# Gate and up of a SwiGLU layer by seven block products instead of eight

### What is the reference?

```python
D_MODEL, BATCH, SEQ, D_FF = 2048, 8, 2048, 5632

def _swiglu(h, w_gate, w_up, w_down):
    return (jax.nn.silu(h @ w_gate) * (h @ w_up)) @ w_down
...
        mix_x = jnp.concatenate([pool_x, attn_x], axis=-1) @ w_out[layer]
...
        x = x + g_m[:, None] * mix_x
        hf = _rmsnorm(x, norm_ffn[layer]) * (1.0 + sc_f[:, None]) + sh_f[:, None]
        x = x + g_f[:, None] * _swiglu(hf, w_gate[layer], w_up[layer], w_down[layer])
    return _rmsnorm(x, final_norm)
```

### Which lines change?

The gate and up columns of a block are taken as two block rows of output, the 1,024 tokens as two block columns and the 2,048 channels as two halves, and the 2x2 block product is made by seven products of 8 matmuls (56 a block) in place of 64. Five sums of weight blocks (128x1024, bf16) are made for each block, one block ahead, and the seven products are combined by six tensor operations on PSUM and SBUF; two more make the SwiGLU products. All of these are on VectorE. Five sums of activation blocks are made once a pass. They stand in the other pass's columns of `CP` and `QT`, so the mixer's output for the second 1,024 tokens is stored to DRAM and loaded back before the second pass; a gate row that shared space with the weight sums is stored and loaded back as well. The first three blocks of each pass are computed as before; 82 blocks take the new form. The ring for gate and up has three slots in both passes.

```diff
+    cat_d = nc.dram_tensor("cat2", [2, 128, 8, 1024], BF16, kind="Internal").ap()
+    g0_d = nc.dram_tensor("g0row", [1, D], F32, kind="Internal").ap()
...
+                    if gi == 0:
+                        s.dma("pool", g0_d, GB.ap[0:1, 0, :], "g_gr", reads=[GB.k(0)], writes=["g0row"])
...
+        def cat_store(b_, part, j0, j1, q0, q1, grp):
+            s.dma("sp", cat_d[part][:, j0:j1, q0 - 1024:q1 - 1024], b_.ap[:, j0:j1, q0:q1], grp, reads=[b_.k((j0, j1), (q0, q1))], writes=[("cat2", part, j, q) for j in range(j0, j1) for q in range(q0, q1, 512)])
...
+            if si == 25 * 9 + 6:
+                cat_store(CP, 0, 0, 6, 1024, 2048, "g_cs0")
+                cat_store(QT, 1, 0, 8, 1024, 1536, "g_cs1")
...
+        SX = [Slot("X%d" % p, ["D2", "D3"], "g_r3_x%d" % p, rows=(QT, 0, 1024 * p)) for p in range(2)]
...
+                put("wo", k, [SA, SB, SC] if p == 0 else (SD[0:2] if k < 2 else [SA, SB] + SD))
+            gates.append(len(items3))
             for q in range(4):
                 for f in range(11):
-                    put("wgu", 11 * q + f, many)
+                    put("wgu", 11 * q + f, [SA, SB, SC])
                 for n in range(4):
-                    put("wd", 4 * q + n, [SX] if (q == 3 and n == 3) else [SA, SB])
+                    if (q, n) == (3, 3):
+                        gates.append(len(items3))
+                    put("wd", 4 * q + n, [SX[p]] if (q, n) == (3, 3) else [SA, SB])
...
+        TS = [buf(GB.off, [128, 3, 1024], BF16), None]
+
+        class Sums:
+            def __init__(self, c0):
+                self.c0, self.c1 = c0, 1024 - c0
+
+            def left(self, m):
+                c0, c1 = self.c0, self.c1
+                b_, lo = {1: (CP, c1), 2: (CP, c1 + 512), 3: (CP, c0), 4: (QT, c0 + 512), 5: (QT, c1), 6: (CP, c0 + 512), 7: (QT, c0)}[m]
+                return b_, lo
...
+            def rows(self, m, a, b, op, eng="dve"):
+
+                quarter = {"11": (CP, self.c0), "21": (CP, self.c0 + 512), "12": (QT, self.c0), "22": (QT, self.c0 + 512)}
+                ab, al = quarter[a]
+                bb, bl = quarter[b]
+                ob, ol = self.left(m)
+                for h in range(2):
+                    r = slice(4 * h, 4 * h + 4)
+                    s.op(eng, lambda e, r=r: e.tensor_tensor(out=ob.ap[:, r, ol:ol + 512], in0=ab.ap[:, r, al:al + 512], in1=bb.ap[:, r, bl:bl + 512], op=op),
+                         reads=[ab.k((4 * h, 4 * h + 4), (al, al + 512)), bb.k((4 * h, 4 * h + 4), (bl, bl + 512))], writes=[ob.k((4 * h, 4 * h + 4), (ol, ol + 512))])
...
+            def weights(self, slot, i):
+
+                def q(x):
+                    lo = {"11": 0, "21": 1024, "12": 2048, "22": 3072}[x]
+                    return slot.at(lo, 1024).rearrange("p (a b) -> p a b", a=8), slot.keys(lo, 1024)
+
+                def one(dst, a, b, op):
+                    (aa, ak), (ba, bk) = q(a), q(b)
+                    oa, ok = (self.sum_ap(i, dst), self.sum_k(i, dst)) if isinstance(dst, int) else q(dst)
+                    return lambda: s.op(SUM_ENG[dst], lambda e: e.tensor_tensor(out=oa, in0=aa, in1=ba, op=op), reads=[ak, bk], writes=[ok])
+
+                return [one(2, "21", "22", ALU.add), one("21", "21", "11", ALU.subtract), one(0, "11", "22", ALU.add),
+                        one(1, "11", "12", ALU.add), one("12", "12", "22", ALU.subtract)]
+
+            def product(self, m, slot, i, b, first):
+                lb, lo = self.left(m)
+                raw = {2: 0, 3: 2048, 4: 1024, 5: 3072}
+                if m in raw:
+                    def w(kc):
+                        return slot.at(raw[m] + kc * 128, 128)
+                    wk = slot.keys(raw[m], 1024)
+                else:
+                    v = {1: 0, 6: 1, 7: 2}[m]
+
+                    def w(kc):
+                        return self.sum_ap(i, v)[:, kc, :]
+                    wk = self.sum_k(i, v)
+                s.op("pe", [lambda e, kc=kc: e.matmul(bank(b), lhsT=w(kc), rhs=lb.ap[:, kc, lo:lo + 512], start=(first and kc == 0), stop=(kc == 7), skip_group_check=True) for kc in range(8)],
+                     reads=[wk, lb.k(None, (lo, lo + 512))], writes=[ps(b)])
+
+            def unit(self, fl, half, slot, i, ahead):
+
+                Y, Z, X, W = [4 * half + x for x in range(4)]
+                td, te, tg = sg[i], tmp3[0], tmp3[1]
+                ahead = list(ahead)
+
+                def fill(n):
+                    for _ in range(n):
+                        if ahead:
+                            ahead.pop(0)()
+
+                def tt(out, a, b, op):
+                    def of(x):
+                        return (bank(x), ps(x)) if isinstance(x, int) else ((x.ap, x.k()) if isinstance(x, Buf) else x)
+                    (oa, ok), (aa, ak), (ba, bk) = of(out), of(a), of(b)
+                    s.op("dve", lambda e: e.tensor_tensor(out=oa, in0=aa, in1=ba, op=op), reads=[ak, bk], writes=[ok])
+
+                self.product(4, slot, i, Y, True)
+                s.op("act", lambda e: e.activation(out=td.ap, in_=bank(Y), func=AF.Copy), reads=[ps(Y)], writes=[td.k()])
+                self.product(5, slot, i, Z, True)
+                tt(td, Z, td, ALU.subtract)
+                self.product(1, slot, i, X, True)
+                tt(te, X, td, ALU.subtract)
+                fill(2)
+                self.product(2, slot, i, Y, False)
+                s.op("act", lambda e: e.activation(out=tg.ap, in_=bank(Y), func=AF.Silu), reads=[ps(Y)], writes=[tg.k()])
+                self.product(3, slot, i, Z, False)
+                tt(te, Z, te, ALU.add)
+                tt(te, Y, te, ALU.subtract)
+                fill(1)
+                self.product(7, slot, i, X, False)
+                tt(td, X, td, ALU.subtract)
+                s.op("act", lambda e: e.activation(out=td.ap, in_=td.ap, func=AF.Silu), reads=[td.k()], writes=[td.k()])
+                fill(2)
+                self.product(6, slot, i, W, True)
+                tt((actT.ap[:, fl, 0:512], actT.k(fl, (0, 512))), Z, td, ALU.mult)
+                tt(te, W, te, ALU.subtract)
+                tt((actT.ap[:, fl, 512:1024], actT.k(fl, (512, 1024))), te, tg, ALU.mult)
+                fill(9)
...
+        SUM_ENG = {0: "dve", 1: "dve", 2: "dve", "21": "dve", "12": "dve"}
...
+        cat_store(CP, 0, 6, 8, 1024, 2048, "g_cs0")
+        cat_store(QT, 1, 0, 8, 1536, 2048, "g_cs1")
...
+            def ahead():
+
+                slot, i = ring3_take(), nu["i"] % 2
+                nu["i"] += 1
+                nxt["slot"], nxt["i"] = slot, i
+                return S.weights(slot, i)
...
-                    for i in range(3):
-                        gate_up(c0, i, 1, sl[i], kparts=((0, 8), (8, 12), (12, 16)) if i == 0 else ((0, 16),))
-                        ring3_done(sl[i])
+                    S.rows(5, "11", "12", ALU.add)
+                    gate_up(c0, 0, 1, sl[0], kparts=((0, 8), (8, 12), (12, 16)))
+                    ring3_done(sl[0])
+                    S.rows(1, "11", "22", ALU.add)
+                    gate_up(c0, 1, 1, sl[1])
+                    ring3_done(sl[1])
+                    S.rows(2, "21", "22", ALU.add)
+                    S.rows(7, "12", "22", ALU.subtract)
+                    gate_up(c0, 2, 1, sl[2])
+                    ring3_done(sl[2])
+                    for f in ahead():
+                        f()
+                    S.rows(6, "21", "11", ALU.subtract)
                     f0 = 3
                 for fl in range(f0, 11):
-                    slot = ring3_take()
-                    for st_ in range(2):
-                        gate_up(c0, fl, st_, slot)
+                    slot, i = nxt["slot"], nxt["i"]
+                    S.unit(fl, half, slot, i, ahead() if fl < 10 else [])
                     ring3_done(slot)
-                last = q == 3
+                    half = 1 - half
+                b0 = 4 * half
                 if last:
+                    s.dma("sp", GB.ap[:, 2, :], fn_d.partition_broadcast(128), "g_sm0", writes=[GB.k(2)])
                     if p == 0:
-                        s.dma("sp", GB.ap[:, 2, :], fn_d.partition_broadcast(128), "g_sm0", writes=[GB.k(2)])
-                    r3["gate"] = None
+                        s.dma("sp", GB.ap[:, 0, :], g0_d.partition_broadcast(128), "g_sm1", reads=["g0row"], writes=[GB.k(0)])
+                        for b_, part in ((CP, 0), (QT, 1)):
+                            s.dma("sp", b_.ap[:, :, 1024:2048], cat_d[part], "g_cs%d" % part, reads=[("cat2", part, j, q_) for j in range(8) for q_ in (1024, 1536)], writes=[b_.k(None, (1024, 2048))])
+                    r3["gate"] = gates.pop(0) if gates else None
                     ring3_load()
...
+                        down(t, n, (t + b0) % 8, slot, last, parts=((0, 10), (10, 11)) if n == 0 and t in (0, 4) else ((0, 11),))
+                        if n == 3 and t == 1:
+                            sums = ahead()
```

(70 more changed lines are left out.)

### What does the profiler show before the change?

The page is one execution under the profiler, slowest core; times in us unless marked ns, Lnnn a source line. Parts: engine busy times, 40 slices in busy tenths (PEclk is TensorE's granted clock), DMA queues, the critical chain, the costliest instruction groups (busy, mean ns, idle before and its releaser), DMA issues.

```text
span 2858.4 us, 39659 instructions; the slowest of 8 cores (2845.2 to 2858.4 us)
## 1 busy us (share of the span) xinstructions
PE 2712.9 (95%) x15252; PEld 1332.2 (47%) x15252; DVE 1064.2 (37%) x1756; ACT 721.7 (25%) x1235; POOL 166.5 (6%) x279
## 2 busy tenths in 40 slices
PE   2799989999999999999999999799999999999996
PEld 2354446666544444444444444344444444444443
DVE  2327668885341042133124116431051042033026
ACT  4323678889342000000000012141000000000012
POOL 1002320000000000000000000000000000000000
PEclk7799999999999999999999999899999999999998
DMA  9892128877433443334344349944256147228314
GB/s 214 203 182 40 31 76 253 287 272 212 113 71 65 80 76 74 74 69 86 74 76 80 74 85 186 224 72 74 41 83 106 36 73 121 50 43 136 65 37 142
DMA packets 56089, 311.26 MB, mean 109 GB/s; under 512 B 5184, under 2 KB 5728, under 8 KB 26720
## 3 DMA queue, kind: packets, MB, share of 16 engines
q0 software_dynamic: 40496, 205.71, 38.9%
q1 hardware_dynamic: 15408, 103.02, 10.7%
HBM read 475.58 MB, written 16.79 MB: 172 GB/s over the span
## 4 chain that ended last, share of the span: by engine, by line
PE 86%; DMA 5%; issue 3%; DVE 3%; ACT 2%; DVEq 0%; POOL 0%; ACTq 0%; another core or an unknown queue 0%; SPq 0%; POOLq 0%
PE ps L948 42%; PE ps L961 19%; PE ps L408 10%; PE ps L904 5%; PE ps L690 4%; PE ps L708 4%; DMA out<-arena 1%; DMA arena<-x 1%; DMA arena<-win 1%; ACT arena L362 1%; DMA arena<-wd 1%; DVE arena L885 1%; PE ps L377 1%; DVE arena L714 0%; PE ps L329 0%
## 5 line engine op out<-in xcount | busy, mean ns | idle before, releaser
L948 PE MATMUL ps<-arena 128*128 128x512 bf16 x5632 | 1218.2, 379 | 2.1 <-DVE arena L932 2.1
L948 PEld LDWEIGHTS ps<-arena 128*128 128x128 bf16 x5632 | 550.5, 98 | 664.6 <-issue 2.4
L961 PE MATMUL ps<-arena 128*128 128x512 bf16 x2816 | 610.9, 380 | 2.4 <-DMA arena<-wd 2.4
L957 DVE TENSOR_TENSOR arena<-ps,arena 128x512 bf16<-128x512 f32 x176 | 121.7, 691 | 1070.3 <-PE ps L948 1062.0
L956 ACT ACTIVATE arena<-ps 128x512 f32<-128x512 f32 x176 | 105.1, 597 | 1522.3 <-PE ps L948 1522.3
L961 PEld LDWEIGHTS ps<-arena 128*128 128x128 bf16 x2816 | 276.0, 98 | 336.1 <-issue 5.1
L885 DVE TENSOR_TENSOR arena<-ps,arena 128x512 f32<-128x512 f32 x320 | 220.9, 690 | 298.8 <-PE ps L961 216.3
L408 PE MATMUL ps<-arena 128*128 128x512 bf16 x1312 | 301.2, 388 | 5.8 <-DVE arena L394 5.8
L693 ACT ACTIVATE arena<-ps 128x1024 bf16<-128x1024 f32 x288 | 276.4, 1021 | 32.7 <-PE ps L690 28.1
L886 DVE TENSOR_TENSOR arena<-arena 128x512 f32<-128x512 f32 x320 | 221.6, 692 | 65.6 <-DMA arena<-x 32.1
L904 PE MATMUL ps<-arena 128*128 128x512 bf16 x1024 | 226.9, 384 | 16.1 <-DVE arena L885 16.1
(11 more groups left out here) (85 smaller groups left out, 973.8 us busy)
## 6 DMA issues: line engine op xcount, KB each, us to landing
arena<-wgu POOLq DMA_DIRECT2D x88, 1024.0 KB, 8.8
arena<-wadat SPq DMA_DIRECT2D x64, 1024.0 KB, 7.1
arena<-wd POOLq DMA_DIRECT2D x30, 1408.0 KB, 11.0
arena<-x POOLq DMA_DIRECT2D x16, 1024.0 KB, 19.4
arena<-wada POOLq DMA_DIRECT2D x8, 2048.0 KB, 32.3
arena<-x SPq DMA_DIRECT2D x16, 1024.0 KB, 10.0
arena<-wo POOLq DMA_DIRECT2D x16, 1024.0 KB, 19.0
out<-arena SPq DMA_DIRECT2D x15, 1024.0 KB, 5.2
```

The source lines that it names most:

```text
L948: s.op("pe", [lambda e, kc=kc, g_=g_, b=b: e.matmul(bank(b), lhsT=slot.at(g_ * 2048 + kc * 128, 128), rhs=cat_ap(kc, *cr), start=(kc == 0) ...
L957: s.op("dve", lambda e: e.tensor_tensor(out=actT.ap[:, fl, ar[0]:ar[1]], in0=bank(ub_), in1=sgb.ap, op=ALU.mult), reads=[ps(ub_), sgb.k()] ...
L961: s.op("pe", [lambda e, fl=fl: e.matmul(bank(b), lhsT=actT.ap[:, fl, t * 128:(t + 1) * 128], rhs=slot.at(fl * 512, 512), start=(fl == 0), ...
```

### What were the times without the change?

| | before |
|---|---|
| time, median of 3 | 2878.88 us (2878.41 to 2883.33) |
| profiled execution, span of the slowest core (other cores from 2845.2) | 2858.4 us |
| TensorE matmul busy | 2712.9 us (95%) |
| VectorE busy | 1064.2 us (37%) |
| ScalarE busy | 721.7 us (25%) |
| chain that ended last: TensorE / DMA / issue / VectorE | 86% / 5% / 3% / 3% |

### What was predicted before the run?

TensorE was taken as the bound where the change acts: 142 us of matmuls saved less 21 us given back make 121 us, for a forecast of 2758 us, range 2738 to 2805.

### What happened to the run time?

The kernel now needs 4.4% less time.

The changed kernel takes 2750.99 us (median) against 2878.64 us for the kernel before in the same runs: a ratio of 0.9558 with a 95% interval of 0.9527 to 0.9589, or 127.7 us less (the interval leaves 118 to 136 us). An execution is longer when some cores have a lower clock in it: a whole die in one of the four here (3093.2 us, which the ratio leaves out), or a pair of cores ahead of the changed part, as cores 6 and 7 in the profiled one, with 0.86 from 200 to 400 us where core 3 has 1.00. Cores 0 to 5 of that execution span 2715.6 to 2719.5 us, against 2845.2 to 2858.4 us on the eight cores before.

What follows compares the result with a forecast made beforehand.

Steps and rivals of the forecast that it cites:

- TensorE is the bound and stays it: Gate and up blocks: TensorE falls from 13.8 to 12.1 us a block; VectorE needs 10.0 us at the lower sum price.
- 656 x 0.216 = 142 us: Gate and up: 8 of 64 matmuls less in 82 blocks, 216 ns each, all on the path.
- Weight sums at 0.69 us, the lower bound: VectorE's five sums a block, 1024 bf16 elements each: lower price 0.69 us, twice the bf16 tensor_scalar's 347 ns.
- Weight loads do not bind: Gate and up weights: loads land in 8.8 us against some 17 us that three slots leave.
- 10 us given back where the sums begin: Where the first sums follow the last ordinary block: a loss of about 5 us a pass.
- 5 us given back to the stores and loads through DRAM: Loads of the stored mixer output join a stretch already at 0.90 DMA share: a loss of 5 us.
- 6 us given back to shorter groups: Gate and up matmuls: small waits between more and shorter groups lose 6 us.
- 21 us were set aside: Total loss taken off the 142 us for first sums, DRAM loads and shorter groups.
- the 121 us of the forecast: Whole kernel: predicted net gain, 142 - 21 = 121 us.
- The dearer price of a sum (1.22 us): Rival in gate and up blocks: VectorE binds at about 12.9 us a block, gain near 60 us; no separate chance given.
- a gap of 0.08 us for each operation: VectorE's need for a block: 13 hand-overs of about 0.08 us each, an estimate.

### Why was the prediction right?

The main cause: the change takes 656 matmuls of 128x512 from stretches in which TensorE is never idle. With that count alone taken from the kernel before (14 of 16 channel blocks in 82 column blocks, nothing else changed), core 3 needs 140.1 us less from its first output-projection matmul to the end; the changed kernel needs 132.2 us less (2115.33 against 1983.13 us), and the timed median fell from 2878.64 to 2750.99 us, by 127.7. The forecast was 2758 us, in a range of 2738 to 2805.

- **TensorE is the bound and stays it.** Right. A quarter of gate and up (11 blocks) went from 151.95 to 132.95 us on core 3, with TensorE busy for all of it. The kernel with the count alone and the kernel without weight sums take the same 132.95 us, with VectorE busy for 15.9 and 59.4 us against 89.3 us in the change. In these quarters VectorE's work is hidden entirely.
- **656 x 0.216 = 142 us.** Right: 140.1 us for the count alone.
- **Weight sums at 0.69 us, the lower bound.** Right: 685 ns for 1024 bf16 elements, where an f32 operation of 512 takes 692. The Trainium skill ("VectorE: DVE Perf Modes", "Walkthrough: the 8-slice pipeline in each mode") has packed 16-bit tensor_tensor at two results a cycle; the trace agrees, with 685 ns for twice the elements.
- **Weight loads do not bind.** Right: they land in 9.2 us (8.8 before), and no wait of TensorE in gate and up ends on one.
- **10 us given back where the sums begin.** Somewhat too much. The first product of each pass waits 2.3 us for the first two weight sums, 4.7 us in all. In the second pass TensorE then runs for a further 3.4 us at half the clock, about 1.7 us more. So about 6.5 us can be seen. The changed kernel without its weight sums needs 9.7 us less, but the other 3 us lie ahead of the sums, between the passes.
- **5 us given back to the stores and loads through DRAM.** Too much: the kernel without them needs 1983.51 us on the same core and stretch, the change 1983.13; nor are the whole spans shorter (2713.2 to 2722.1 us on six cores, against 2715.6 to 2719.5). The change has a wait of 1.1 us for a down weight there, but the kernel without the transfers has such waits too (3.0 us), so they do not come from them.
- **6 us given back to shorter groups.** Not there: 616 matmuls in groups of 8 take 132.95 us, as in groups of 14.
- **So 21 us were set aside and 7.9 us were lost**, against the kernel with the count alone; most of the 7.9 are the 6.5 us where the sums begin. The timed gain came out 7 us above the 121 us of the forecast, but its interval is 118 to 136 us: the time alone would fit a loss of 21 us as well as one of 7.9, and it is the stretches of core 3 that tell them apart.
- **The dearer price of a sum (1.22 us) would make VectorE bind at 12.9 us a block and leave a gain near 60 us.** This rival was mis-sized, and its own sum gives 12.7 us, not 12.9. With ten sums a block, which adds more than the dearer price would (five operations against 5 x 0.53 = 2.65 us), VectorE went round in 12.63 us and a quarter took 137.0 us, 4.0 us more than the change; 82 blocks of it make 30 us, where 120 were expected of that run. So by this run, as an estimate, the dearer price would have left a gain of 100 us or more and not 60. The wrong step was to add durations and a gap of 0.08 us for each operation, for which no row was named: 18 operations took 0.70 us each from start to start, not 0.74 to 0.77, because an operation that does not wait for the one before starts 0.60 us after it, ahead of its end at 0.68.

Left open: the kernel without sums also gains about 2 us between the passes against the kernel with the count alone (355.5 against 357.4 us), all of it ahead of the output projection's last matmuls; no run tells that apart from its spread.

### What carries over to other kernels?

Where one engine is busy for all of a stretch and another for a tenth, as here, work can be moved across at its full price, as long as the other's need for a block, counted from start to start in a timeline, stays below the first one's new time. Price what is not in any row by bounds from the nearest shapes, and ask at which bound the other engine would bind. Look for the losses at the seam where the pipeline starts, not in its steady part: here the six later quarters, of 132.95 us each, were free of them.

### What did the runs show of the hardware?

Operations of VectorE overlap when the second does not wait for the first. Timeline of VectorE after, core 3:

```profile
1156.94 0.68 DVE L1016 TENSOR_TENSOR arena<-arena 128x1024 bf16<-128x1024 bf16 x1
1157.54 0.68 DVE L1052 TENSOR_TENSOR arena<-ps,arena 128x512 f32<-128x512 f32 x1
1158.14 1.48 DVE L1016 TENSOR_TENSOR arena<-arena 128x1024 bf16<-128x1024 bf16 x2
1159.54 1.28 DVE L1052 TENSOR_TENSOR arena<-ps,arena 128x512 bf16<-128x512 f32 x2
1160.92 0.69 DVE L1052 TENSOR_TENSOR arena<-arena 128x512 bf16<-128x512 f32 x1
```

Starts of independent operations lie 0.60 us apart (1156.94, 1157.54, 1158.14), less than the 0.68 us that each is recorded for. The pair at 1158.14, of which the second works in place on what the first reads, takes 1.48 us, so its starts lie 1.48 - 0.69 = 0.79 us apart. The Trainium skill ("VectorE: DVE Perf Modes", "The DRAIN you can't avoid") reports that chained copies take the same time with a semaphore after each as without. For the sums and products here the measurement differs: the wait costs about 0.79 - 0.60 = 0.19 us.

In this kernel a short wait of TensorE can cost more than itself. Windows of core 3 after, around the first product of the second pass:

```profile
1880.00:1886.80 6.80, 6.80 (x32) 2.92 (x30) 5.23 (x5) 0.60 (x1) 0.53 (x1) 1.00 0.71 137
1886.80:1890.40 3.60, 1.26 (x7) 0.61 (x7) 3.25 (x6) 0.00 (x0) 0.53 (x1) 0.99 0.76 109
1890.40:1893.80 3.40, 3.40 (x10) 1.18 (x8) 2.90 (x3) 0.60 (x1) 0.00 (x0) 0.50 1.05 217
1893.80:1900.00 6.20, 6.20 (x30) 2.82 (x29) 2.91 (x5) 0.60 (x1) 0.00 (x0) 1.00 0.16 32
```

After a wait of 2.3 us the granted clock was 0.50 (1.2 GHz) for 3.4 us, then 1.00 (2.4 GHz) again; this is why the first 448 products of that pass take 98.54 us and, without the weight sums and so without the wait, 96.69 us. On this core the wait of the same length in the first pass was not followed by it (96.85 us). The other cores bear this out. Six cores each of the changed kernel and of the kernel without the transfers have these 448 products as one piece of their chain: in the second pass they take 98.5 us on all twelve, in the first on three (the other nine 96.85). Without the weight sums they take 96.69 us in both passes on all six cores read. What tells the waits apart that are followed by the lower clock stays open.
